# Each expert unit's down projection behind its own up projection, and both weight loads of an expert issued together, in a one-core diffusion step with 64 experts

## The chip, the cores and the metric

The kernel runs on one core of a Trainium2 chip as one launch. The metric is the device time of that core in microseconds (us), the median of several runs. Lower is better.

## The reference

One layer of a diffusion backbone over 128 context tokens and 256 latent tokens of width 1024, all in float32: a modulation, a mixer (attention heads and RWKV-7 scans), and a mixture of 64 experts with a shared expert. The change lies in the experts, of which the reference says:

```python
def expert(acc, e):
    wg, wu, wd, ge = e
    y = (jax.nn.silu(x2 @ wg) * (x2 @ wu)) @ wd
    return acc + ge[:, None] * y, None
routed, _ = lax.scan(expert, zeros, (expert_wg, expert_wu, expert_wd, gates.T))
shared = (jax.nn.silu(x2 @ shared_wg) * (x2 @ shared_wu)) @ shared_wd
```

Here `x2` holds the 384 normed tokens. Each token has 6 experts with a gate above zero. `wg` and `wu` are 1024 x 256, `wd` is 256 x 1024. All weights of the 64 experts are 201 MB.

## The kernel before, in words

The program is written by hand: each engine has its own list of instructions, and semaphores order them. Up to about 487 us it computes the mixer and the routing. The rest is the experts' part, 36 **steps** (`STEPS`, numbered from 0). Steps 0 to 2 are the shared expert on one tile of 128 tokens each. Steps 3 to 35 are the 33 **units** 0 to 32 of `UNITS`: a single (one expert, 128 rows of tokens), a pair (two experts, 64 rows each) or a triple (64, 32 and 32 rows). From step 9 to step 33 the units repeat as triple, single, pair; step 34 is a pair and step 35 a triple. Experts are sorted by their number of tokens at run time, and an expert's rank gives its place.

The experts are loaded in the order j = 0 to 63, each as an up load (`load_13`, L590, gate and up weights together, 2 MB) and a down load (`load_d`, L596, 1 MB). There are five slots in SBUF (`SLOT`). Load j goes into the slot that an earlier expert `HAD[j]` had: its up load waits for `gu_ps`, the up products of that expert's step, its down load for `dn_ps`, the down products of that step. All loads stand in one list on SP (L620 to L627), and a load that waits holds up all that stand behind it. The order there is: up load j, then down load j - 2. Each load first reads the expert's number into a register (L618).

A step n on TensorE (PE) is: `up_step(n)` (L2458: the products with gate and up weights, into a PSUM bank); `tokens_t(m+1)`, the transposes of the next unit's gathered tokens; `made`, products that build the token lists of a later unit; a `down_step` (L2492); and `hid_step(n)` (L2486), two transposes of the hidden rows. Between `up_step(n)` and `hid_step(n)` ScalarE (ACT) takes the silu (L1101) and VectorE (DVE) multiplies (L1582). After `hid_step(n)` ACT copies the transposed hidden rows (L1124), which the step's own down products need. In the kernel before, the `down_step` within step n is that of step n - 1:

```python
            for n in range(2, N_STEP):
                ...
                up_step(n)
                ...
                if n < N_STEP - 1:
                    down_step(n - 1)
                ...
                hid_step(n)
            down_step(N_STEP - 1)
```

DVE and ACT evict a down product, each one half (`out_half`, L1599 and L1117), scaled by the gates. GpSimd (POOL) gathers the tokens of a unit three units ahead (L752) and scatters a unit's rows to `expert_rows` in DRAM (L759); rows of a list that hold no token are dropped by the bounds check. Every third unit from 8 on (`IN_PLACE`: the pairs, and the last triple) isn't scattered: PE multiplies its rows by a matrix that DVE builds (`tokens_of`, L1733), six `piece` products in the up step two units later, and DVE adds them (L1743).

At the end step 35 has down products of step 34 first, then three products that bring sums into PSUM (`tokens_so_far`), then its own up products. When all scatters have landed, SP loads the scattered rows back (L654), and PE and DVE add them up (L1805), normalise and store.

Of the kernel before, what the change touches and what calls it, by code (L numbers as in the profile page):

```python
# [27 lines left out]
E_N = 64  # L28
# [8 lines left out]
N_STATIC, N_SINGLE, N_MID, N_SMALL = 4, 12, 32, 20  # L37
# [41 lines left out]
def places():  # L79


    left = [None] + [j for _, at in UNITS for j in at]
    slot, had, nth = list(range(N_STATIC)), [None] * N_STATIC, [0] * N_STATIC
    for j in range(N_STATIC, E_N):
        old = left[j - N_STATIC]
        slot.append(NSLOT - 1 if old is None else slot[old])
        had.append(old)
        nth.append(0 if old is None else nth[old] + 1)
    return slot, had, nth


SLOT, HAD, NTH = places()
# [13 lines left out]
N_STEP = len(STEPS)  # L106
STEP_OF = {m: n for n, (kind, m) in enumerate(STEPS) if kind == "E"}
S_LAST = STEPS.index(("S", 2))


def new_lists(n):
# [157 lines left out]
def program(nc, A, O):  # L269
    ctx = ExitStack()  # L270
    with ctx:
# [5 lines left out]
        def sem(name):  # L277
            if name not in names:
                names[name] = ctx.enter_context(nc.semaphore(name))
            return names[name]  # L280
# [198 lines left out]
        def unit_list(m):  # L479
            return lists[:, m, :] if m in LIST_OF else slist[:, UNITS[m][0][0], :]  # L480
# [14 lines left out]
        def _(sp):  # L495
# [96 lines left out]
            def load_d(j, e):  # L592
                k = SLOT[j]
                if HAD[j] is not None:
                    sp.wait_ge(sem("dn_ps"), STEP_OF[LOADS[HAD[j]][0]] + 1)
                sp.dma_start(slotd[k], A["wd"][e]).then_inc(sem(f"d_wd{k}"), 16)  # L596
# [18 lines left out]
            sp.wait_ge(sem("rank"), 6)  # L615
            sp.wait_ge(sem("gu_ps"), S_LAST + 1)
            def expert(j):
                return sp.value_load(expert_at[0:1, j:j + 1], min_val=0, max_val=E_N - 1)  # L618

            for j in range(N_STATIC, E_N):  # L620
                load_13(j, expert(j))
                if j == N_STATIC + 2:
                    sp.wait_ge(sem("dn_ps"), S_LAST + 1)
                if j - 2 >= N_STATIC:
                    load_d(j - 2, expert(j - 2))
            for j in range(E_N - 2, E_N):
                load_d(j, expert(j))  # L627
            sp.wait_ge(sem("xt2"), N_UNIT - 2)
            for s in range(2):
# [16 lines left out]
            for t in range(TT):  # L646
# [3 lines left out]
                for hf in range(2):  # L650
                    if hf:
                        sp.wait_ge(sem("dn_ps"), STEP_OF[unit] + 1)
                    n = slice(hf * TOP_K * D // 2, (hf + 1) * TOP_K * D // 2)
# [9 lines left out]
        def _(pool):  # L663
# [101 lines left out]
            gather(1)  # L765
            pool.wait_ge(sem("gu_ps"), S_LAST + 1)
            pool.memset(xg[2], 0.0).then_inc(sem("zero"), 1)
# [53 lines left out]
        def _(act):  # L821
# [288 lines left out]
            def out_half(n):  # L1110
                kind, m = STEPS[n]
                act.wait_ge(sem("dn_ps"), n + 1)
                if kind == "S":
                    act.activation(ysh[:, m, 512:1024], ps[:, 6, :], ACT.Copy).then_inc(sem("ya"), 1)
                    return
                rows_taken(act, m)
                act.activation(yb[m % 2][:, 512:1024], ps[:, 6, :], ACT.Copy,  # L1117
                               scale=unit_list(m)[:, 2:3].bitcast(F32)).then_inc(sem("ya"), 1)
# [12 lines left out]
            out_half(0)  # L1131
            for n in range(2, N_STEP):
                kind, m = STEPS[n]
                if n == N_STEP - 1:
                    out_half(n - 1)
                silu(n)
                if n == 2:
                    act.wait_ge(sem("rank"), 8)
                    act.activation(by_expert[:, 0:512], ps[:, 7, :], ACT.Copy)
                    act.activation(by_expert[0:64, 512:640], ps[0:64, 3, 0:P], ACT.Copy).then_inc(sem("rank"), 1)  # L1140
                if n == S_LAST:
                    tokens_t(0)
                elif m + 1 < N_UNIT:
                    tokens_t(m + 1)
                if n < N_STEP - 1:
                    out_half(n - 1)
                hidden_t(n)
            out_half(N_STEP - 1)
            act.wait_ge(sem("route"), 5)
            flag = act.value_load(flagi[0:1, 0:1], min_val=0, max_val=1)  # L1150
            with act.If(flag > 0):
                for b in range(3):
                    with act.Fori(0, E_N) as e:
                        n = e + b * E_N
# [27 lines left out]
        def _(dve):  # L1182
# [409 lines left out]
            def out_half(n):  # L1592
                kind, m = STEPS[n]
                dve.wait_ge(sem("dn_ps"), n + 1)
                if kind == "S":
                    dve.tensor_copy(ysh[:, m, 0:512], ps[:, 5, :]).then_inc(sem("yv"), 1)
                    return
                rows_taken(dve, m)
                dve.tensor_scalar(yb[m % 2][:, 0:512], ps[:, 5, :], unit_list(m)[:, 2:3].bitcast(F32), None,  # L1599
                                  ALU.mult).then_inc(sem("yv"), 1)  # L1600
# [126 lines left out]
            def tokens_of(m):  # L1727

                dve.wait_ge(sem("slist"), 2 + LIST_OF[m] + 1)
                if added(m) > 6:  # L1730
                    dve.wait_ge(sem("piece"), added(m) - 6)
                for t in range(TT):
                    ins = dve.tensor_scalar(tmat[:, t, :], iota1, lists[:, m, 3:4].bitcast(F32), -float(P * t),  # L1733
                                            ALU.subtract, ALU.is_equal)
                ins.then_inc(sem("tmat"), 1)
# [9 lines left out]
            for n in range(2, N_STEP):  # L1745
                kind, m = STEPS[n]
                if n - 2 > S_LAST and m - 2 in IN_PLACE:
                    for i in range(6):
                        add_piece(m - 2, i)
                if n == N_STEP - 1:  # L1750
                    out_half(n - 1)
                    hidden(n)
                    break
                hidden(n)
                if n == S_LAST:
                    tokens_t(0)
                elif m + 1 < N_UNIT:
                    tokens_t(m + 1)
                out_half(n - 1)
                if n == 2:  # L1760
                    by_load()
                begun = new_lists(n - 1) if n > 2 else ()
                for u in begun:
                    list_of(u, begun[-1])
                for u in new_lists(n):
                    slots_of(u)
                if kind == "E" and m - 1 in IN_PLACE:
                    tokens_of(m - 1)
            out_half(N_STEP - 1)
            dve.wait_ge(sem("route"), 5)  # L1770
            flag = dve.value_load(flagi[0:1, 0:1], min_val=0, max_val=1)
            with dve.If(flag > 0):
# [23 lines left out]
                for b in range(3):  # L1796
                    with dve.Fori(0, E_N) as e:
                        n = e + b * E_N
# [31 lines left out]
        def _(pe):  # L1830
# [661 lines left out]
            def down_step(n):  # L2492

                kind, m = STEPS[n]
                pe.wait_ge(sem("hta"), n + 1)
                if n:
                    pe.wait_ge(sem("yv"), n)
                    pe.wait_ge(sem("ya"), n)
                if kind == "S":
                    down(5, hidT[n % 2], sd(4), "dn_ps")  # L2500
                    return
                ranks, at = UNITS[m]
                for j in at:
                    pe.wait_ge(sem(f"d_wd{SLOT[j]}"), 16 * (NTH[j] + 1))
                if len(ranks) == 1:
                    down(5, hidT[n % 2], sd(SLOT[at[0]]), "dn_ps")
                    return
                for hf in range(2):
                    for c in range(2):
                        for i, r in parts_of(at):  # L2510
                            ins = mm(ps[r, 5 + hf, :], hidT[n % 2][:, c, r],
                                     sd(SLOT[at[i]])[:, c, hf * 512:(hf + 1) * 512], c == 0, c == 1)
                ins.then_inc(sem("dn_ps"), 1)
# [48 lines left out]
            for n in range(2, N_STEP):  # L2562
                kind, m = STEPS[n]
                if n == N_STEP - 1:
                    down_step(n - 1)
                    pe.wait_ge(sem("xtv"), N_UNIT)
                    pe.wait_ge(sem("xta"), N_UNIT)
                    tokens_so_far()
                up_step(n)
                if n == 2:  # L2570
                    experts_t()
                if n == S_LAST:
                    tokens_t(0)
                elif m + 1 < N_UNIT:
                    tokens_t(m + 1)
                begun = new_lists(n - 1) if n > 2 else ()
                for u in begun:
                    made(u, begun[0])
                if n < N_STEP - 1:
                    down_step(n - 1)  # L2580
                if n == 2:
                    by_load()
                hid_step(n)
            down_step(N_STEP - 1)
            pe.wait_ge(sem("route"), 5)
            flag = pe.value_load(flagi[0:1, 0:1], min_val=0, max_val=1)
            with pe.If(flag > 0):
                pe.wait_ge(sem("yv"), N_STEP)
                pe.wait_ge(sem("ya"), N_STEP)
                for b in range(3):  # L2590
                    with pe.Fori(0, E_N) as e:
                        n = e + b * E_N
# [123 lines left out]
```

## Time and profile before

| what | value |
|---|---|
| median of 3 runs | 1071.04 us (1069.72 to 1073.56) |
| the profiled execution | 1071.88 us, its span 1070.1 us |
| PE busy | 950.2 us, 89% of the span |
| DVE, ACT, POOL busy | 404.0, 219.4, 131.3 us |
| loads issued by SP | 280.19 MB, 64 up loads and 64 down loads among them |
| mean granted TensorE clock | 0.958 of full speed |

The page cuts the span into 40 slices of 26.8 us; the experts' part begins in slice 19. Idle time of an engine counts only where the chain of waits passes through it. The time between issue and landing of a load holds the time in which it stood behind other loads.

### The profile page before, as it was taken

How to read it: one execution, taken by the hardware profiler on the slowest of the kernel's cores; microseconds unless marked ns; L12 is line 12 of the kernel's file. 1: busy time of each engine (PE TensorE's matmuls, PEld its weight loads, DVE VectorE, ACT ScalarE, POOL GpSimd, SP SyncE). 2: the span in 40 equal slices, each digit the busy share in tenths (PEclk: the TensorE clock that was granted, in tenths of full speed). 3: DMA queues.
4: the chain of work that ended last, by engine and by line, in shares of the span. 5: the costliest groups of instructions: out<-in, count | busy, mean ns of one | idle time of the engine just before them, and what ended most of it. 6: DMA issues, size and time to landing. Idle time of an engine off the chain costs nothing.

```text
span 1070.1 us, 18173 instructions
## 1 busy us (share of the span) xinstructions
PE 950.2 (89%) x7350; PEld 497.2 (46%) x7350; DVE 404.0 (38%) x996; ACT 219.4 (21%) x457; POOL 131.3 (12%) x135
## 2 busy tenths in 40 slices
PE   4799998988999899999999969898898979897886
PEld 1364454556887774564544424343334434332222
DVE  1105486776363843553222222222222313131218
ACT  2211544233232221311111111110101111111012
POOL 0001003611051200010111110101101010101000
PEclk9899999999899999989999989999989999998999
DMA  9983549100312209182699999999999999999896
GB/s 368 393 305 114 184 175 337 58 1 2 92 47 81 81 4 338 55 365 102 225 375 411 422 422 385 422 395 424 401 409 372 425 410 413 375 413 413 332 346 249
DMA packets 46902, 298.06 MB, mean 279 GB/s; under 512 B 10820, under 2 KB 12612, under 8 KB 25936
## 3 DMA queue, kind: packets, MB, share of 16 engines
q1 hardware_dynamic: 38320, 280.19, 66.0%
q0 software_dynamic: 8496, 16.68, 4.2%
q8 instruction: 60, 0.98, 0.4%
q14 instruction: 26, 0.21, 0.1%
HBM read 294.33 MB, written 25.99 MB: 299 GB/s over the span
## 4 chain that ended last, share of the span: by engine, by line
PE 69%; DMA 16%; DVE 10%; issue 2%; ACT 1%; SPq 1%; DVEq 0%; ACTq 0%
PE ps L1834 63%; DMA arena<-in_w 13%; PE ps L1837 6%; DMA arena<-in_w_in 2%; DMA arena<-in_w_ada 1%; DVE arena L1250 1%; DVE arena L1733 0%; DVE arena L1516 0%; DVE arena L1479 0%; DVE arena L1813 0%; DVE arena L488 0%; DVE arena L1538 0%; DVE arena L1805 0%; DVE early L1815 0%; SPq L618 0%
## 5 line engine op out<-in xcount | busy, mean ns | idle before, releaser
L1834 PE MATMUL ps<-arena 64*64 64x32 f32 (+9 forms) x5966 | 728.7, 384 | 76.7 <-DMA arena<-in_w 43.7
L1834 PEld LDWEIGHTS ps<-arena 64*64 64x64 f32 (+4 forms) x5966 | 345.1, 149 | 394.1 <-issue 303.9
L1582 DVE TENSOR_TENSOR arena<-arena,ps 128x256 f32<-128x256 f32 x36 | 15.2, 422 | 220.7 <-ACT arena L1101 220.6
L1101 ACT ACTIVATE arena<-ps 128x256 f32<-128x256 f32 x36 | 13.8, 383 | 340.5 <-PE ps L1834 340.5
L1837 PEld LDWEIGHTS ps<-const,arena 128*128 128x128 f32 x486 | 61.4, 171 | 47.1 <-issue 38.7
L1837 PE MATMUL ps<-const,arena 128*128 128x128 f32 x486 | 78.2, 292 | 3.3 <-DVE arena L1582 1.0
L1743 DVE TENSOR_TENSOR arena<-arena,ps 128x512 f32<-128x512 f32 x51 | 35.1, 688 | 67.7 <-PE ps L1834 67.7
L1250 DVE SCALAR_TENSOR_TENSOR arena<-ps,col,arena 128x127 f32<-128x127 f32 (+1 forms) x60 | 24.9, 414 | 67.0 <-ACT arena L870 65.0
L1834 PE MATMUL ps<-arena,small 128*32 128x512 f32 x192 | 28.1, 676 | 15.9 <-DMA arena<-in_w_ada 15.9
L759 POOL DMA_INDIRECT expert_rows<-arena x12 | 12.5, 1044 | 228.4 <-DVE arena L1720 135.5
L1834 PE MATMUL ps<-modrow,arena 128*128 128x64 f32 (+1 forms) x96 | 33.9, 471 | 5.6 <-DVE arena L1733 4.1
L759 POOL DMA_INDIRECT expert_rows<-modrow,arena x12 | 12.3, 1028 | 211.1 <-DVE arena L1720 124.3
L1599 DVE TENSOR_SCALAR arena<-ps,arena 128x512 f32<-128x512 f32 x17 | 12.8, 751 | 58.9 <-PE ps L1834 58.9
L1834 PE MATMUL ps<-arena,early 64*128 64x384 f32 (+4 forms) x82 | 30.7, 508 | 4.6 <-DVE arena L1260 2.4
L1599 DVE TENSOR_SCALAR modrow<-ps,arena 128x512 f32<-128x512 f32 x16 | 12.0, 751 | 54.5 <-PE ps L1834 54.5
L1834 PE MATMUL ps<-arena,const 128*128 128x512 f32 (+4 forms) x144 | 31.8, 356 | 0.0
L488 POOL TENSOR_TENSOR arena<-arena 128x384 f32<-128x384 f32 x20 | 19.8, 1008 | 60.4 <-ACT arena L900 31.2
L1018 ACT ACTIVATE arena<-ps 128x512 f32<-128x512 f32 x36 | 21.4, 597 | 24.7 <-PE ps L1837 24.7
L1834 PEld LDWEIGHTS ps<-arena,const 128*128 128x128 f32 x144 | 21.3, 198 | 10.8 <-issue 10.4
L1589 DVE COPY arena<-ps 128x512 f32<-128x512 f32 x33 | 22.8, 691 | 6.0 <-PE ps L1837 5.4
L1834 PEld LDWEIGHTS ps<-modrow,arena 128*128 128x128 f32 x96 | 13.0, 192 | 25.7 <-DVE arena L1743 15.3
L711 POOL TENSOR_TENSOR arena<-arena,const 128x512 f32<-128x512 f32 x12 | 15.5, 1311 | 74.6 <-ACT arena L1012 74.6
(237 smaller groups left out, 677.0 us busy)
## 6 DMA issues: line engine op xcount, KB each, us to landing
arena<-in_w SPq DMA_DIRECT2D x64, 2048.0 KB, 18.0
arena<-in_wd SPq DMA_DIRECT2D x64, 1024.0 KB, 17.2
arena<-in_w_ada SPq DMA_DIRECT2D x24, 1024.0 KB, 6.5
expert_rows<-in_c_zero SPq DMA_DIRECT2D x1, 9216.0 KB, 35.9
arena<-expert_rows SPq DMA_DIRECT2D x6, 1536.0 KB, 15.7
arena<-in_w_in SPq DMA_DIRECT2D x3, 2048.0 KB, 20.7
arena<-in_w_out SPq DMA_DIRECT2D x8, 512.0 KB, 5.5
arena<-mod_scratch SPq DMA_DIRECT2D x7, 512.0 KB, 9.1
```

What stands on the lines that cost most here:

```text
L488: return eng.tensor_tensor(out.rearrange("p (b t) -> p b t", b=3), in0.rearrange("p (b t) -> p b t", b=3), in1, ALU.mult)
L711: pool.tensor_tensor(m, m, rep(cst(f"in{d}"), 4), ALU.mult).then_inc(sem("rk_m"), 1)
L759: pool.indirect_dma_start(out=yk_d, out_offset=bass.IndirectOffsetOnAxis(ap=unit_list(n)[:, 0:1], axis=0), in_=yb[n % 2], in_offset=None, ...
L1018: act.activation(Y[d].rearrange("p j h t -> p (j h t)"), ps[:, d, :], ACT.Copy).then_inc(sem("t_ev"), 1)
L1101: act.activation(sgl[n % 2], ps[:, 2 + n % 2, 0:FF], ACT.Silu).then_inc(sem("sg"), 1)
L1250: ins = dve.scalar_tensor_tensor(out=zs[:, j, a:e], in0=b[:, a + off:e + off], scalar=cc(m + j), in1=zs[:, j, a:e], op0=ALU.mult, op1=ALU.add)
L1582: dve.tensor_tensor(hid[n % 2], sgl[n % 2], ps[:, 2 + n % 2, FF:2 * FF], ALU.mult).then_inc(sem("hid"), 1)
L1589: dve.tensor_copy(xgT[m % 2][:, 0:4, :].rearrange("p c t -> p (c t)"), ps[:, 0, :]).then_inc(sem("xtv"), 1)
L1599: dve.tensor_scalar(yb[m % 2][:, 0:512], ps[:, 5, :], unit_list(m)[:, 2:3].bitcast(F32), None, ALU.mult).then_inc(sem("yv"), 1)
L1743: dve.tensor_tensor(y, y, ps[:, 7, :], ALU.add).then_inc(sem("added"), 1)
L1834: return pe.matmul(out, lhsT, rhs, start=start, stop=stop, skip_group_check=True)
L1837: return pe.transpose(out, in_, ident[0:n, 0:n])
```

## The change

From step 9 on a step's down products stand behind its own `hid_step`, no longer in the next step; step 8 (`FIRST_SHORT`) does the down products of step 7 and its own. The evictions on DVE and ACT move along; on DVE the eviction of step n now stands behind the building of the lists and of the matrix in step n. On SP the down load j now stands directly behind the up load j. The wait for the shared expert's last down products stands where the load's slot had no expert before it (`HAD[j]` is None, which is j = 4 alone).

```diff
+FIRST_SHORT = S_LAST + 6
...
             for j in range(N_STATIC, E_N):
                 load_13(j, expert(j))
-                if j == N_STATIC + 2:
+                if HAD[j] is None:
                     sp.wait_ge(sem("dn_ps"), S_LAST + 1)
-                if j - 2 >= N_STATIC:
-                    load_d(j - 2, expert(j - 2))
-            for j in range(E_N - 2, E_N):
                 load_d(j, expert(j))
...
-                if n == N_STEP - 1:
-                    out_half(n - 1)
                 silu(n)
...
-                if n < N_STEP - 1:
+                if n <= FIRST_SHORT:
                     out_half(n - 1)
                 hidden_t(n)
-            out_half(N_STEP - 1)
+                if n >= FIRST_SHORT:
+                    out_half(n)
...
                 if n == N_STEP - 1:
-                    down_step(n - 1)
                     pe.wait_ge(sem("xtv"), N_UNIT)
                     pe.wait_ge(sem("xta"), N_UNIT)
                     tokens_so_far()
...
-                if n < N_STEP - 1:
+                if n <= FIRST_SHORT:
                     down_step(n - 1)
                 if n == 2:
                     by_load()
                 hid_step(n)
-            down_step(N_STEP - 1)
+                if n >= FIRST_SHORT:
+                    down_step(n)
```

The first place is the list on SP at the loads of experts 5 and 6. `in_w` is an up load, `in_wd` a down load; TENSOR_LOAD and ISA read the expert's number. Before:

```order
L590 ISA [waits gu_ps]
L590 DMA arena<-in_w 128x4096
L618 TENSOR_LOAD early
L618 ISA x2
L590 ISA [waits gu_ps]
L590 DMA arena<-in_w 128x4096
L618 TENSOR_LOAD early [waits dn_ps]
L618 ISA x2
L596 ISA
L596 DMA arena<-in_wd 128x2048
```

With the change, from the up load of expert 4 on:

```order
L593 ISA
L593 DMA arena<-in_w 128x4096
L621 TENSOR_LOAD early [waits dn_ps]
L621 ISA x2
L599 ISA
L599 DMA arena<-in_wd 128x2048
L621 TENSOR_LOAD early
L621 ISA x2
L593 ISA [waits gu_ps]
L593 DMA arena<-in_w 128x4096
L621 TENSOR_LOAD early
L621 ISA x2
```

The up loads of experts 5 and 6 stood ahead of the first wait for down products; now that wait stands behind the up load of expert 4, and a further one behind each up load after it.

The second place is PE in steps 8 and 9. The rows with 128x512 x8 are the up products of a single, 32x512 x32 those of a triple, 64x512 x8, 128x512 x4 and 32x512 x16 the down products of a pair, a single and a triple; 128x128 x8 and x2 are the transposes of tokens and of hidden rows. Before:

```order
L1834 MATMUL ps<-arena 128x512 x8
L1837 MATMUL ps<-const,arena 128x128 x8
L1834 MATMUL ps<-arena,const 128x6 x3
L1834 MATMUL ps<-arena 64x512 x8
L1837 MATMUL ps<-const,arena 128x128 x2
L1834 MATMUL ps<-arena 32x512 x32
L1837 MATMUL ps<-const,arena 128x128 x8
L1834 MATMUL ps<-arena 128x9 x3
L1834 MATMUL ps<-arena 128x512 x4
L1837 MATMUL ps<-const,arena 128x128 x2
L1834 MATMUL ps<-arena 128x512 x8
```

With the change:

```order
L1835 MATMUL ps<-arena 128x512 x8
L1838 MATMUL ps<-const,arena 128x128 x8
L1835 MATMUL ps<-arena,const 128x6 x3
L1835 MATMUL ps<-arena 64x512 x8
L1838 MATMUL ps<-const,arena 128x128 x2
L1835 MATMUL ps<-arena 128x512 x4
L1835 MATMUL ps<-arena 32x512 x32
L1838 MATMUL ps<-const,arena 128x128 x8
L1835 MATMUL ps<-arena 128x9 x3
L1838 MATMUL ps<-const,arena 128x128 x2
L1835 MATMUL ps<-arena 32x512 x16
```

The single's four down products moved from step 9 to the end of step 8, ahead of the triple's up products, and between the lists and the hidden rows of step 9 nothing is left.

## Rows read from the trace of the kernel before

**Rows 1.** The page, parts 1 and 2: PE, and the DMA engines in 40 slices.
```profile
PE 950.2 (89%) x7350; PEld 497.2 (46%) x7350; DVE 404.0 (38%) x996; ACT 219.4 (21%) x457; POOL 131.3 (12%) x135
...
DMA  9983549100312209182699999999999999999896
GB/s 368 393 305 114 184 175 337 58 1 2 92 47 81 81 4 338 55 365 102 225 375 411 422 422 385 422 395 424 401 409 372 425 410 413 375 413 413 332 346 249
```

**Rows 2.** Busy time by stretches: stretch, its length, engines, PEclk, DMA share, GB/s.
```profile
core 0: us, PE busy (x) PEld busy (x) DVE busy (x) ACT busy (x) POOL busy (x), PEclk, DMA share, GB/s
624.00:928.00 304.00, 270.80 (x1368) 112.63 (x1368) 81.35 (x232) 34.94 (x72) 29.18 (x29) 0.97 0.98 404
690.00:700.00 10.00, 8.74 (x19) 3.35 (x20) 3.92 (x9) 0.00 (x0) 0.00 (x0) 1.00 1.00 424
810.00:820.00 10.00, 10.00 (x62) 3.94 (x50) 1.93 (x7) 1.43 (x4) 2.02 (x2) 1.00 0.81 312
530.00:540.00 10.00, 10.00 (x50) 4.57 (x47) 2.16 (x9) 0.98 (x2) 2.18 (x2) 1.00 0.69 236
540.00:560.00 20.00, 20.00 (x84) 8.81 (x84) 5.19 (x20) 2.90 (x6) 4.33 (x4) 1.00 1.00 420
```

**Rows 3.** The chain that ended last: start, length, what; four of its loads.
```profile
603.18 0.33 SPq L596
...
604.27 19.79 DMA arena<-in_w
...
659.70 14.76 DMA arena<-in_w
...
912.77 15.46 DMA arena<-in_w
...
969.83 26.33 DMA arena<-in_w
...
996.30 15.93 PE ps L1834 x44
```

**Rows 4.** Up loads of experts, by their line: time from issue to landing.
```profile
DMA to landing us min/median/max: 7.8/18.0/29.3
```

**Rows 5.** Waits of PE, 540 to 1015 us: total, times, longest.
```profile
PE ps L1834 <- DMA arena<-in_w: 43.7, 9, 8.3
PE ps L1834 <- DVE arena L1733: 8.2, 6, 1.4
```

**Rows 6.** SP in order of time: first loads of the list, and the last.
```profile
536.31 0.33 SPq L590 DMA_DIRECT2D arena<-in_w  x1
537.40 0.33 SPq L596 DMA_DIRECT2D arena<-in_wd  x1
538.48 0.33 SPq L590 DMA_DIRECT2D arena<-in_w  x1
...
996.32 0.33 SPq L590 DMA_DIRECT2D arena<-in_w  x1
1017.09 2.51 SPq L596 DMA_DIRECT2D arena<-in_wd  x3
```

**Rows 7.** PE in order of time, steps 4 to 7: idle before in brackets.
```profile
537.05 4.27 PE L1834 MATMUL ps<-arena 128*128 128x6 f32 x14
...
549.79 3.65 PE L1834 MATMUL ps<-arena 128*64 128x512 f32 x16
...
553.81 7.09 PE L1834 MATMUL ps<-arena 128*64 128x512 f32 x32
560.83 1.16 PE L1837 MATMUL ps<-const,adarow 128*128 128x128 f32 x8
```

**Rows 8.** PE in order of time, steps 34 and 35.
```profile
1017.97 3.65 PE L1834 MATMUL ps<-arena 128*64 128x512 f32 x16 [0.64 <-ACT arena L1124]
1021.55 2.84 PE L1834 MATMUL ps<-arena,const 128*128 128x512 f32 x6
1024.32 7.07 PE L1834 MATMUL ps<-arena 128*32 128x512 f32 x64
1032.36 0.51 PE L1837 MATMUL ps<-const,arena 128*128 128x128 f32 x2 [0.96 <-DVE arena L1582]
1033.33 3.64 PE L1834 MATMUL ps<-arena 128*32 128x512 f32 x32 [0.47 <-ACT arena L1124]
```

**Rows 9.** PE in step 34's up products: a pair's two products, then a piece.
```profile
999.96 1.08 PE L1834 MATMUL ps<-arena 128*64 128x512 f32 x4
1000.97 1.12 PE L1834 MATMUL ps<-modrow,arena 128*128 128x512 f32 x2
1002.03 1.08 PE L1834 MATMUL ps<-arena 128*64 128x512 f32 x4
```

More of the change, by code:

```diff
@@ L1750, in _ @@
                 if n == N_STEP - 1:
-                    out_half(n - 1)
                     hidden(n)
@@ L1758, in _ @@
                     tokens_t(m + 1)
-                out_half(n - 1)
+                if n <= FIRST_SHORT:
+                    out_half(n - 1)
                 if n == 2:
@@ L1768, in _ @@
                     tokens_of(m - 1)
+                if n >= FIRST_SHORT:
+                    out_half(n)
             out_half(N_STEP - 1)
@@ L2578, in _ @@
                     made(u, begun[0])
-                if n < N_STEP - 1:
+                if n <= FIRST_SHORT:
                     down_step(n - 1)
@@ L2583, in _ @@
                 hid_step(n)
-            down_step(N_STEP - 1)
+                if n >= FIRST_SHORT:
+                    down_step(n)
             pe.wait_ge(sem("route"), 5)
```

## The prediction, made before the changed kernel ran

> **What bounds the kernel now.** I read the page first, then the stretches, then the chain that ended last. The page has PE busy for 89% of the span, which looks like the bound, and its DMA row stands at 9 from slice 22 to slice 38 [rows 1]. So two resources are nearly full, and the stage must tell which of them sets the pace.
>
> From 624 to 928 us the units repeat as triple, single, pair. PE is busy for 270.8 of these 304 us and idle for 33 [rows 2]. Over the whole experts' part it waits 43.7 us in 9 waits for up loads, and in 6 waits 8.2 us for the matrices that DVE builds [rows 5]. In the chain each repeat ends with an up load, the last of the triple's three: they land at 604.27 + 19.79 = 624.06, at 674.46, and, six repeats after the first, at 928.23 [rows 3]. That is (928.23 - 624.06) / 6 = 50.7 us for a repeat.
>
> What must the DMA engines move in 50.7 us? Six experts of 2048 + 1024 KB are 18.9 MB; three gathers and two scatters of 128 rows of 4 KB are 2.6 MB if every row is moved. 21.5 MB in 50.7 us are 424 GB/s, and 424 GB/s is what a stretch moves whose DMA share is 1.00 [rows 2]. So the load stream has no room: a repeat takes as long as its bytes. The 404 GB/s over the 304 us [rows 2] are lower because rows without a token are dropped; I take it that some engines of the 16 still carry nearly all their rows, and a load has landed only when the slowest has. An up load alone lands after 7.8 us, the median one after 18.0 [rows 4]: 10 us of queue stand ahead of it. At 424 GB/s an up load is 4.9 us of stream, a down load 2.5, a gather or scatter 1.2. The sum below is therefore made in stream time.
>
> **The change, part by part.**
>
> *PE's order.* Each down product from step 8 to 35, 28 of them, now waits for its own hidden rows. The two places where that shows today are 0.64 and 0.47 us [rows 8], so 28 x 0.55 = 15 us of new idle PE time. The other wait, for silu and multiplication, is 0.96 us where nothing covers it [rows 8]; in steps 9 to 34 the transposes, 1.16 us [rows 7], cover it: nothing. Removed: DVE builds the matrix before the down products are over, so most of the 8.2 us of waits for it [rows 5] goes. Net 7 us more PE idle time in 27 steps, under the 43.7 us that PE waits for loads anyway: nothing on the path. If that cover were gone, it would cost the 7 us.
>
> *SP's order, where the stream starts.* Today up load 7 goes out at 536.31 and up load 8 at 538.48 [rows 6], and from 540 on the DMA share is 1.00, against 0.69 in the 10 us before [rows 2]: the stream is full from about 538.5 and stays so. With the change up load 7 stands behind down load 6, which waits for step 4's down products, over at 541.3, and up load 8 behind down load 7, which waits for step 5's, over at 553.4 [rows 7]. At 1.1 us an issue up load 8 leaves at 554.7, 16 us later. Between 541.5 and 553.5 the stream has down load 6, up load 7, a gather and a scatter, 9.8 us of work, and runs dry. When down load 7 refills it (at about 555.8, from 553.6 and the 2.2 us by which a load starts after its issue, my estimate from 7.8 less 4.9 and the landing), today's stream has carried 17.3 us: up loads 7 and 8, down loads 5 and 6, a gather and a scatter, 4.9 + 4.9 + 2.5 + 2.5 + 2.4 = 17.2. The new one has carried all of this but up load 8. So the stream is **4.9 us late**, and what is lost in a full stream isn't won back. Bounds: 0 if the stream has room later, and 7 if step 7, whose up load 7 would land some 1 us before PE wants it at 553.81 [rows 7], is held up by 1 or 2 us. I take 5.
>
> *The middle.* Per repeat nothing changes in the bytes. The queue must not run dry: after a triple's down products three slots are free, 22 us of loads, and the next slots come some 19 us later with the single. That is thin but enough; the single's up load also leaves earlier. Nothing on the path, and 3 us a repeat if it ran dry.
>
> *The end.* Today the last up load is issued at 996.32 and the last three down loads at 1017.09 [rows 6], after everything else. Up load 60 landed at 969.83 + 26.33 = 996.16 [rows 3]; behind it come down load 58, up load 61, down load 59, up load 62, down load 60, up load 63: 3 x 7.4 = 22.2, so the last up load lands at 1018.4. PE starts step 35's up products only at 1024.32 [rows 8], 5.9 us later. With the change each up load has two more down loads ahead of it, 4.9 us, since down loads 61 and 62 move ahead of up load 63. Up load 60 lands at 996.16 + 5 + 4.9 = 1006.1. From there PE has: step 34's up products, 15.9 us as now [rows 3], or 14.2 at the full clock (six pairs and pieces of 2.07 us [rows 9] and two rows of a pair's products of 0.9); transposes 1.2; hidden rows 0.5; wait 0.6; down products 3.65; the sums 2.84 [rows 8]. That is 23 to 24.7 us, so 1029.1 to 1030.8. The last up load lands at 1018.4 + 5 + 4.9, and 1.2 for the scatter of step 33, now issued before it: 1029.5. Step 35 starts at 1029.1 to 1030.8 in place of 1024.32, 4.8 to 6.5 us late. The last scatter follows the down products of step 34 and moves by as much. All after that (step 35, rows loaded back, sums, store) is the same work in the same order.
>
> *Sum.* +5 for the start, +4.9 for the order in the stream, less what the old end wasted between up load and use: **+5.5 us**. The profiled execution took 1071.88 us, 1.8 over its span and 0.8 over the median of the runs; the same shift on the median gives 1071.04 + 5.5 = **1076.5 us**. About 0.3%, 3.2 us, is what a measurement of this kernel tells from no change.
>
> By the Trainium skill, *DMA: Bandwidth & Descriptors*, section *Where 436 GB/s comes from*, the ports allow 435 GB/s; by it a repeat could take 49.4 us, 1.3 less than it does, and over eight repeats the sum would be 10 us lower, at 1066. No 10 us stretch listed here is above 424, and I hold to the row.
>
> **The rivals.**
>
> *Faster: SP's list holds the triple up, not the stream.* In the chain the triple's last up load is issued at 604.27, right behind a down load (603.18) that waited for down products [rows 3]. With the change it leaves some 5 us earlier against the work before it, straight after the single's up products. It decides if the stream has room in the middle. For it: the share falls to 0.81 at 312 GB/s between 810 and 820 [rows 2]. Against it: the loads in question land 14.8 to 19.8 us after issue [rows 3], not 7.8. The most that it can give is the room, (424 - 404) / 424 x 304 = 14 us, and some 3 in the last repeats; with the late start 1071 - 17 + 5 = 1059. In this case the PE waits shrink. Chance 0.14.
>
> *No difference: the late start is made up.* If a third of that room can be used, the 5 us are won back in the dips, and the end loses nothing more, since step 35 used its up load 5.9 us after landing. 1068 to 1074. Chance 0.19.
>
> *Much slower: PE becomes the bound.* Then the 15 us of new waits show, or the queue runs dry once a repeat, 8 x 3 us on top. PE's work in a repeat would have to pass 50.7; it is 45.1 now (270.8 / 6) [rows 2], and 0.5 more with the net of the waits. 1084 to 1095. Chance 0.07.
>
> **How the numbers follow.** The forecast, a full stream that starts late, has 0.60, and 1073.5 to 1080 for itself (start 2 to 8). With the rivals: slower 0.66, same 0.20, faster 0.14. A range that leaves out less than 2 in 10 takes in no difference, the nearer half of the faster case and the beginning of the slowest: 1066 to 1084.
>
> **What would show it.** Right: the landings of the triples' last up loads still 50.7 us apart, and the first of them some 10 to 12 us after 624; a dry stretch of DMA between 540 and 556, up load 8 issued near 554.7; PE starting the last step's up products near 1030; a wait of about 0.5 us ahead of each down product; the waits for matrices gone; PE's waits for up loads about as large as now. Wrong: repeats clearly under 50 us, or a stream at 424 GB/s from end to end with an earlier end (then SP's list was the bound); repeats above 52 us, or PE waiting for its own hidden rows in the chain (then PE was).

## The result, and the profile after

The changed kernel takes **1087.67 us** (median of 3 runs, 1084.76 to 1091.18) against 1071.04 before: ratio 1.0174, 95% interval 1.0135 to 1.0214, which is 14.5 to 22.9 us. It is slower, as forecast, but by 16.6 us in the medians where 5.5 were forecast, and outside the range. The profiled execution's span is 1085.9 us (before 1070.1).

The page of the kernel after, parts 1 and 2, which answers to [rows 1]:

```profile
PE 955.9 (88%) x7350; PEld 499.3 (46%) x7350; DVE 403.7 (37%) x996; ACT 221.8 (20%) x457; POOL 131.1 (12%) x135
...
DMA  9982549000303127372579999999999999999985
GB/s 371 392 310 89 194 178 340 30 1 3 124 14 121 40 58 292 114 307 78 203 298 413 424 426 395 421 424 370 404 415 423 370 420 378 422 377 427 368 327 216
```

PE works no more than 6 us longer, and the DMA row is again a wall of 9s, which begins one slice later (slice 22, counted from 1, in place of 21). What differs first stands ahead of the wall: slices 20 and 21, which moved 225 and 375 GB/s before move 203 and 298 now. The same can be read in the busy time by stretches after, in the columns of [rows 2]:

```profile
645.00:950.00 305.00, 272.27 (x1368) 111.88 (x1368) 81.08 (x232) 36.92 (x72) 30.22 (x30) 0.96 0.99 404
700.00:710.00 10.00, 9.53 (x73) 4.21 (x66) 3.60 (x13) 2.05 (x4) 0.22 (x1) 1.00 1.01 426
527.10:536.40 9.30, 9.24 (x29) 6.50 (x30) 0.69 (x1) 0.60 (x1) 0.00 (x0) 0.61 0.01 2
540.00:560.00 20.00, 20.00 (x84) 9.90 (x82) 4.40 (x14) 2.92 (x6) 2.66 (x3) 1.00 0.81 313
```

The first two lines say that six repeats are what they were: 272 us of PE work in 305 us, at 404 GB/s, with 426 GB/s where the stream is full. The last two are new: from 540 to 560 us the DMA engines have a share of 0.81 in place of 1.00, and from 527 to 536 they stand still while PE has a granted clock of 0.61, that is, part of the stretch at the lower of its two levels. The chain that ended last shows what came before:

```profile
516.44 10.67 DMA arena<-h_scratch,arena
...
610.98 34.63 DMA arena<-in_w
...
657.10 0.39 ACT arena L1124
...
927.25 23.07 DMA arena<-in_w
...
1019.57 20.43 DMA arena<-in_w
```

The triples' last up loads land at 645.61 (624.06 before, [rows 3]) and, six repeats later, at 950.32: 50.8 us a repeat, as before, and an up load takes 18.3 us in the median from issue to landing (18.0 in [rows 4]). But the first of the triples' loads is 21.5 us late. The line of ACT is its copy of the hidden rows, for which a triple's down products wait; the account of the prediction comes back to it. The last line is the last up load of all: it lands at 1040.00, and step 35 now waits for it, where it began at 1024.32 without a wait before [rows 8]. The first line was nowhere in the chain before: a **gather** on POOL, the tokens of unit 2. SP and PE in order of time after show both its ends; SP first (down load 4, up load 5, and later up load 8, which answers to [rows 6]):

```profile
515.26 0.33 SPq L599 DMA_DIRECT2D arena<-in_wd  x1
516.35 0.33 SPq L593 DMA_DIRECT2D arena<-in_w  x1
...
562.34 0.33 SPq L593 DMA_DIRECT2D arena<-in_w  x1
```

PE after, step 4, the first line of step 5 and that of step 35's up products (idle time before in brackets):

```profile
514.57 7.03 PE L1835 MATMUL ps<-arena 128*128 128x512 f32 x16
527.15 1.97 PE L1838 MATMUL ps<-const,arena 128*128 128x128 f32 x8 [5.56 <-DMA arena<-h_scratch,arena]
528.92 1.28 PE L1835 MATMUL ps<-arena 128*128 128x9 f32 x6
530.06 1.42 PE L1835 MATMUL ps<-arena,const 128*128 128x3 f32 x6
531.34 5.15 PE L1835 MATMUL ps<-arena 128*128 128x512 f32 x8
...
536.65 7.09 PE L1835 MATMUL ps<-arena 128*64 128x512 f32 x32
...
1040.13 7.07 PE L1835 MATMUL ps<-arena 128*32 128x512 f32 x64 [1.22 <-DMA arena<-in_w]
```

The same stretch of steps 4 and 5 before, which the rows ahead of the prediction don't hold: PE, then SP, then POOL's gather, then the DMA traffic from 517.5 to 519 us with the gather's time to landing:

```profile
516.19 7.03 PE L1834 MATMUL ps<-arena 128*128 128x512 f32 x16
523.06 1.05 PE L1837 MATMUL ps<-const,arena 128*128 128x128 f32 x8
523.94 0.74 PE L1834 MATMUL ps<-arena 128*128 128x9 f32 x6
524.53 0.81 PE L1834 MATMUL ps<-arena,const 128*128 128x3 f32 x6
525.20 3.68 PE L1834 MATMUL ps<-arena 128*128 128x512 f32 x8
...
529.04 7.09 PE L1834 MATMUL ps<-arena 128*64 128x512 f32 x32
```

```profile
510.65 13.08 SPq L590 DMA_DIRECT2D arena<-in_w  x2
```

```profile
518.06 1.00 POOL L752 DMA_INDIRECT arena<-h_scratch,arena  x1 [22.29 <-DVE arena L1720]
```

```profile
q1 hardware_dynamic: 8, 0.00, 0.3%
...
arena<-h_scratch,arena POOLq DMA_INDIRECT x1, 4.1
```

Read them side by side. Before, up load 5 goes out at 510.65, as soon as its slot is free, and is over when the gather starts at 518.06: the queue q1, which carries SP's loads, moves 0.00 MB there. The gather lands after 4.1 us, at 522.2, and PE wants it at 523.06: **0.9 us to spare**. After, up load 5 stands behind down load 4, which waits for down products that end at 514.5, and goes out at 516.35, 0.1 us ahead of the gather at 516.44. Now the gather takes 10.7 us. PE waits 5.56 us, and the four groups after the wait take 1.97, 1.28, 1.42 and 5.15 us in place of 1.05, 0.74, 0.81 and 3.68: 3.5 us more at the lower clock. From the start of step 2's up products to that of step 5's were 41.4 us before (487.62 to 529.04) and are 50.7 after (485.99 to 536.65): +9.2, which 5.6 + 3.5 account for.

From the start of step 5 to the end of the span it is 541.1 us before and 549.2 after: +8.2, and all of it is there when step 35 starts (495.3 us after step 5 before, 503.5 after). With the +9.2 that is 17.4 us; the spans differ by 15.8, since the part up to step 2 happened to be 1.6 us shorter in the profile after.

PE's waits from 540 to 1030 us after, which answer to [rows 5]:

```profile
PE ps L1835 <- DMA arena<-in_w: 43.0, 9, 11.8
PE ps L1835 <- ACT arena L1124: 12.8, 26, 0.6
```

### The profile page after: what moved, and what is told of

The parts are those of the page before. It is cut to its first block, busy times and chain, and to the rows that moved or that the text cites. A ratio compares the mean times of both kernels' runs of the same rounds, so it can differ in the third digit from the quotient of the medians.

```text
span 1085.9 us, 18173 instructions
## 1 busy us (share of the span) xinstructions
PE 955.9 (88%) x7350; PEld 499.3 (46%) x7350; DVE 403.7 (37%) x996; ACT 221.8 (20%) x457; POOL 131.1 (12%) x135
## 4 chain that ended last, share of the span: by engine, by line
PE 63%; DMA 24%; DVE 9%; issue 2%; ACT 2%; SPq 1%; DVEq 0%; ACTq 0%
PE ps L1835 58%; DMA arena<-in_w 20%; PE ps L1838 5%; DMA arena<-in_w_in 2%; DMA arena<-h_scratch,arena 1%; DMA arena<-in_w_ada 1%; DVE arena L1249 1%; DVE arena L1478 1%; DVE arena L491 1%; DVE arena L1515 0%; DVE arena L1814 0%; DVE arena L1537 0%; ACT arena L1124 0%; DVE arena L1806 0%; DVE early L1816 0%
## 5 line engine op out<-in xcount | busy, mean ns | idle before, releaser
L1835 PE MATMUL ps<-arena 64*64 64x32 f32 (+11 forms) x5966 | 732.0, 385 | 86.8 <-DMA arena<-in_w 44.2
L1835 PEld LDWEIGHTS ps<-arena 64*64 64x64 f32 (+4 forms) x5966 | 348.8, 149 | 426.9 <-issue 326.7
L1835 PE MATMUL ps<-arena,small 128*32 128x512 f32 x192 | 29.1, 697 | 14.5 <-DMA arena<-in_w_ada 14.4
L759 POOL DMA_INDIRECT expert_rows<-arena x12 | 12.5, 1044 | 222.4 <-DVE arena L1598 159.9
L1018 ACT ACTIVATE arena<-ps 128x512 f32<-128x512 f32 x36 | 21.4, 597 | 24.4 <-PE ps L1838 24.4
L1117 ACT ACTIVATE arena<-ps,arena 128x512 f32<-128x512 f32 x17 | 11.7, 688 | 66.7 <-PE ps L1835 66.7
L1107 ACT ACTIVATE arena<-ps 128x512 f32<-128x512 f32 x33 | 19.7, 597 | 26.6 <-PE ps L1838 26.4
## 6 DMA issues: line engine op xcount, KB each, us to landing
arena<-in_w SPq DMA_DIRECT2D x64, 2048.0 KB, 18.3
```

The source lines that it names most:

```text
L759: pool.indirect_dma_start(out=yk_d, out_offset=bass.IndirectOffsetOnAxis(ap=unit_list(n)[:, 0:1], axis=0), in_=yb[n % 2], in_offset=None, ...
L1018: act.activation(Y[d].rearrange("p j h t -> p (j h t)"), ps[:, d, :], ACT.Copy).then_inc(sem("t_ev"), 1)
L1107: act.activation(xgT[m % 2][:, 4:8, :].rearrange("p c t -> p (c t)"), ps[:, 1, :], ACT.Copy).then_inc(sem("xta"), 1)
L1835: return pe.matmul(out, lhsT, rhs, start=start, stop=stop, skip_group_check=True)
```

## The experiments

Two theories stood at the start. **Mine after the result:** three separate terms add up, the gather that meets up load 5 (some 9 us), the late start of the load stream (4.9), and the order of loads with two more down loads ahead of each up load (the rest); PE's new order costs nothing by itself. **The rival:** PE's order with its 28 waits is what costs, and the loads follow from it. Where an interval is given, the difference in us is worked out from the ratio; the medians can give one that is 1 to 2 us off. In the diffs below "old list" is SP's list before, "new list" the changed one.

**E1: PE's order alone.** The changed order of PE, DVE and ACT, with the old list:

```diff
-                if HAD[j] is None:
+                if j == N_STATIC + 2:
                     sp.wait_ge(sem("dn_ps"), S_LAST + 1)
+                if j - 2 >= N_STATIC:
+                    load_d(j - 2, expert(j - 2))
+            for j in range(E_N - 2, E_N):
                 load_d(j, expert(j))
```

> The changed order on TensorE, VectorE and ScalarE, with the old list of loads. Theory (the load stream is full, and the changed list starts it later and puts more ahead of the last up load): the 12.8 us that TensorE now waits for its own hidden rows hide under its waits for loads, so the time is that of before or a little less, since step 35 no longer has two down products ahead of it: 1066 to 1072. Triples' last up loads land 50.7 us apart, the first near 624. Rival 1 (the new waits ahead of the down products are on the path): 1083 to 1088, as with the whole change.

Measured: 1076.34 us, ratio 1.0062 (1.0037 to 1.0086). Both expectations missed. PE's order by itself costs some 6 us with the old list, not 16.6. PE's waits from 480 to 1030 us in E1:

```profile
PE ps L1838 <- DMA arena<-in_wd: 42.4, 9, 9.2
```

PE now waits mainly for **down** loads; one wait for an up load, of 2.6 us, is left. In the old list down load j stands behind up load j + 2; with the changed order PE wants it one step sooner, and waits while up loads of later experts pass ahead of it. PE's order needs a list that brings the down loads earlier.

**E2: the change with the old start.** As after, but with the old list up to up load 13, and up and down loads together from there:

```diff
                 load_13(j, expert(j))
-                if HAD[j] is None:
+                if j == N_STATIC + 2:
                     sp.wait_ge(sem("dn_ps"), S_LAST + 1)
-                load_d(j, expert(j))
+                if N_STATIC + 2 <= j < 13:
+                    load_d(j - 2, expert(j - 2))
+                if j >= 13:
+                    for i in range(j - 2 if j == 13 else j, j + 1):
+                        load_d(i, expert(i))
```

> The change, but with the old list up to the up load of expert 13 and up and down load together only from there. Theory: the start of the stream is as before; what is left is two down loads more (4.9 us) ahead of each later up load, which the old end had to spare between the last up load's landing and its use: 1068 to 1075; first triple's wait ends near 629 (624 with the old list). Rival 2 (up and down load together cost in every repeat, because an up load waits behind a down load for down products): repeats longer than 50.7 us and 1080 or more. Rival 1: 1083 to 1088.

Measured: 1073.81 us, ratio 1.0036 (1.0017 to 1.0054), so +2 to +6 us. All 28 waits for own hidden rows are there, 13.9 us in sum, and the list is the new one for 51 of its 60 experts; both together cost under 6 us. The greater part of the loss sits in the start of the list, ahead of expert 13. PE in steps 5 and 35 of E2:

```profile
521.66 7.09 PE L1839 MATMUL ps<-arena 128*64 128x512 f32 x32
...
1019.08 7.07 PE L1839 MATMUL ps<-arena 128*32 128x512 f32 x64 [1.23 <-DMA arena<-in_w]
```

Step 35 starts 497.4 us after step 5, 2.1 us later than before. The first triple's last up load lands 8.6 us later than before, counted from step 5, where some 5 were expected.

**E3: up load 5 first.** As after, but with up load 5 ahead of the wait and of down load 4:

```diff
+            load_13(N_STATIC, expert(N_STATIC))
             for j in range(N_STATIC, E_N):
-                load_13(j, expert(j))
-                if HAD[j] is None:
+                if j == N_STATIC:
+                    load_13(j + 1, expert(j + 1))
                     sp.wait_ge(sem("dn_ps"), S_LAST + 1)
+                elif j > N_STATIC + 1:
+                    load_13(j, expert(j))
                 load_d(j, expert(j))
```

> The change with one load moved: the up load of expert 5 goes ahead of the wait for the shared expert's down products, so that it has landed when the gather for unit 2 is issued. Theory: the gather meets one down load of 1 MB in place of 3 MB, TensorE's wait for it in step 4 falls from 5.6 us to 2 or less, without the slow clock behind it; 8 of the 16.6 us go: 1077 to 1081. Rivals 1 and 2: no change, 1084 to 1090.

Measured: 1078.50 us, ratio 1.0080 (1.0060 to 1.0100), 9.2 below after in the medians (10 by the ratios). Down load 4 still goes out 1.2 us ahead of the gather, which lands after 4.7 us; PE in step 4 of E3 doesn't wait:

```profile
520.27 1.04 PE L1841 MATMUL ps<-const,arena 128*128 128x128 f32 x8
```

So down load 4 alone doesn't hold the gather up; it takes up load 5 behind it. Whether up load 5 alone would do it was not run. Between E3 and E2 lies the list from there to up load 13, and with it the start of the stream: 1078.50 - 1073.81 = 4.7 us, with an uncertainty of some 3.

**E4: the meeting alone.** The kernel before with up load 5 behind down load 4, and everything from up load 7 on as before:

```diff
-                if j == N_STATIC + 2:
+                if j == N_STATIC:
                     sp.wait_ge(sem("dn_ps"), S_LAST + 1)
-                if j - 2 >= N_STATIC:
+                    load_d(j, expert(j))
+                if j - 2 > N_STATIC:
                     load_d(j - 2, expert(j - 2))
```

> The kernel before, with the first loads of the list alone in the changed order: up load 4, the wait, down load 4, up loads 5 and 6, then as before. Theory: the gather for unit 2 stands behind 3 MB of loads and lands some 6 us late, TensorE waits for it in step 4, and the whole stream starts later by that and by the slow clock behind it, 8 to 9 us: 1077 to 1081. If only what the stream carries counts, and not when TensorE frees the slots: 1070 to 1072.

Measured: 1080.96 us, ratio 1.0088 (1.0058 to 1.0117): +9.4 (+6.2 to +12.5) with PE's old order and all but the first few loads in the old order. PE in step 4 of E4 shows the wait and the same longer groups behind it:

```profile
533.02 1.97 PE L1838 MATMUL ps<-const,arena 128*128 128x128 f32 x8 [5.90 <-DMA arena<-h_scratch,arena]
```

The profiled execution is E4's longest, 1086.15 us: in it step 3's up products also took 10.04 us in place of 7.11, at a granted clock of 0.71, which the meeting doesn't explain. What tells the meeting from the late start of the stream are the bytes moved from the start of step 2 to 60 us after the start of step 5. Before, after, E3 and E4 (before 487.62 to 589.04, the others from and to the same steps):

```profile
DMA packets 3976, 29.36 MB, mean 289 GB/s; under 512 B 1203, under 2 KB 1203, under 8 KB 1923
...
DMA packets 3684, 26.69 MB, mean 241 GB/s; under 512 B 1103, under 2 KB 1103, under 8 KB 1773
...
DMA packets 3695, 26.77 MB, mean 264 GB/s; under 512 B 1107, under 2 KB 1107, under 8 KB 1778
...
DMA packets 3975, 29.37 MB, mean 257 GB/s; under 512 B 1204, under 2 KB 1204, under 8 KB 1923
```

After is 2.67 MB short, 6.3 us at 424 GB/s. E3, without the meeting, is as short; E4, with the meeting alone, is not short at all. So these are two separate terms.

**E5: the new list alone.** PE, DVE and ACT as before, SP as after:

```diff
-                if j == N_STATIC + 2:
+                if HAD[j] is None:
                     sp.wait_ge(sem("dn_ps"), S_LAST + 1)
-                if j - 2 >= N_STATIC:
-                    load_d(j - 2, expert(j - 2))
-            for j in range(E_N - 2, E_N):
                 load_d(j, expert(j))
```

> The kernel before with the changed order of loads alone; every engine keeps its old order of work. Theory (each half of the change needs the other): an expert's down load waits until the down products that last read its slot are done; in the old order these stand behind the next unit's up products, and with the changed list the up load of a later expert stands behind that down load, so that the up loads for a unit go out only when the unit ahead has begun, and PE waits for them each time: 1115 to 1150 us, with PE's load waits far over 100 us in all. Rival (the changed list costs only what it costs at the start, the gather that waits and the late start of the stream, some 9 and 5 us): 1083 to 1090 us.

Measured: 1216.17 us, ratio 1.1362 (1.1291 to 1.1432), +146 us; PE waits 168 us for up loads. The direction is the theory's and the size is beyond it. The chain that ended last in E5, three of its loads:

```profile
621.68 24.58 DMA arena<-in_w
...
687.32 24.82 DMA arena<-in_w
...
752.75 24.67 DMA arena<-in_w
```

They land 65.9 and 65.3 us apart, in place of 50.7. SP in E5 shows why: the load of 687.32 stands in one burst with four others behind a down load that waited for PE's down products until 681.85, and PE then waits until it has landed at 712.14:

```profile
681.85 0.33 SPq L596 DMA_DIRECT2D arena<-in_wd  x1
...
687.32 0.33 SPq L590 DMA_DIRECT2D arena<-in_w  x1
```

**E6: half the down bytes.** The kernel before, with smaller down loads from the fifteenth expert on:

```diff
-                sp.dma_start(slotd[k], A["wd"][e]).then_inc(sem(f"d_wd{k}"), 16)
+                n = 2 * D if j < 14 else D
+                sp.dma_start(slotd[k][:, 0:n], A["wd"][e][:, 0:n]).then_inc(sem(f"d_wd{k}"), 16)
```

> The kernel before, whose down loads of the experts from the fifteenth on bring only half of their columns (512 KB in place of 1024 KB); it leaves out half of these experts' down weights. Everything else, orders and waits too, is as before. Theory (the bytes of the loads bound the expert part from step 8 on, a repeat of triple, single and pair takes 50.7 us because it brings 15 loads and the gathers' rows at 424 GB/s): the repeat falls to what PE itself needs, 45 to 47 us, and the time to 1030 to 1050 us. Rival (the order and the waits of the list of loads bound it, not the bytes): the repeat stays within 1.5 us of 50.7, and the time over 1058 us.

Measured: 1028.49 us, ratio 0.9608 (0.9547 to 0.9670), 42 us less, 1.5 us under the range of the theory. SP in E6, the same up load of two repeats that lie six apart:

```profile
633.16 0.33 SPq L590 DMA_DIRECT2D arena<-in_w  x1
...
904.43 0.33 SPq L590 DMA_DIRECT2D arena<-in_w  x1
```

(904.43 - 633.16) / 6 = 45.2 us a repeat, in the theory's 45 to 47. Bytes bound the middle, not the list, and with fewer bytes the repeat is 5.5 us shorter, and PE is busy for 97% of it. (A repeat holds 12 loads, six up and six down, not the 15 of the expectation.) The busy time of E6 over these six repeats:

```profile
633.00:904.00 271.00, 262.74 (x1368) 110.03 (x1368) 81.33 (x232) 34.93 (x72) 30.23 (x30) 1.00 0.93 375
```

The same number of matmuls takes PE 262.7 us at a granted clock of 1.00, where it took 270.8 at 0.97 [rows 2]. So PE's own work is 43.8 us a repeat here, and that 45.2 is nearly the 45.1 of [rows 2] is luck. PE waits 12.5 us for loads in all in E6 against 43.7 before [rows 5], and its clock stays up in these repeats.

**E7: down load 5 early.** The kernel before, with down load 5 right behind down load 4, ahead of up load 7:

```diff
                 if j == N_STATIC + 2:
                     sp.wait_ge(sem("dn_ps"), S_LAST + 1)
-                if j - 2 >= N_STATIC:
+                    load_d(j - 2, expert(j - 2))
+                    load_d(j - 1, expert(j - 1))
+                if j - 2 >= N_STATIC + 2:
                     load_d(j - 2, expert(j - 2))
```

> The kernel before with down load 5 issued right behind down load 4, ahead of up load 7, so that it goes out when its slot is free and not behind an up load whose slot comes free some 8 us later; all else as before. Theory (the stream of loads is full from about 538 us on and what stands ahead of that moment sets the end): 1024 KB, 2.5 us at 424 GB/s, move into time in which the DMA engines stand idle, so the time falls by 2 to 3 us, to 1066.5 to 1069.5. Rival (the start of the stream does not carry through to the end, slack eats it): within 1 us of before.

Measured: 1068.54 us (12 runs), ratio 0.9969 (0.9942 to 0.9995), -3.3 us with an interval from -6.2 to -0.5; the medians differ by 1.4 (1069.98 to 1068.54). The busy time of E7 from 530 to 540 us, where [rows 2] have a share of 0.69 at 236 GB/s:

```profile
530.00:540.00 10.00, 10.00 (x48) 4.54 (x45) 2.00 (x8) 0.98 (x2) 2.18 (x2) 1.00 0.91 339
```

1 MB more in these 10 us is one down load. The time moves the theory's way, and its 2.5 us lie within the interval; so does part of the rival's 1 us. That the start of the stream carries through to the end is likely by this run and by E3 against E2, but E7 alone doesn't prove it.

**E8: a list made for the new order.** The changed order of PE with the old start and down load 5 early up to expert 13, then for each unit all up loads and then all down loads:

```diff
+            starts = {at[0]: at for _, at in UNITS if at[0] >= 14}
...
+            for first in sorted(starts):
+                for j in starts[first]:
+                    load_13(j, expert(j))
+                for j in starts[first]:
+                    load_d(j, expert(j))
```

> The changed order of PE, DVE and ACT (down products right behind their own up products) with a list of loads made for it: the old list with down load 5 early up to expert 13, and from the fifteenth expert on for each unit all of its up loads and then all of its down loads. Theory (three terms make the change slower: the gather behind two loads, the late start of the stream, and the down loads ahead of a unit's later up loads; this list has none of the three): 1064 to 1071 us, so no slower than before and faster by 2 to 3 us if the earlier start carries through. Rival (the changed order of PE itself costs some microseconds by its waits for the hidden rows, 28 of 0.5 us): 1073 to 1080 us.

Measured: 1068.06 us (12 runs), ratio 0.9981 (0.9957 to 1.0005): not to be told from before, 5.7 us below E2 and 19.6 below after. PE's waits from 540 to 1015 us in E8:

```profile
PE ps L1846 <- DMA arena<-in_w: 33.0, 11, 4.3
PE ps L1846 <- ACT arena L1135: 12.8, 26, 0.6
```

The 26 waits for own hidden rows in this stretch are all there, and waits for up loads are 10.7 us shorter [rows 5]: the one has taken the place of the other. With a list that suits it PE's new order costs nothing that these runs can tell, so it isn't what makes the change slow, as the rival at the top has it. It gains nothing either: E7, with PE's old order and the same early down load, is as fast. E7 and E8 are both some 19 us faster than the change as made. Only E7's interval lies below 1.

## Why the prediction was wrong, and where it was right

*The step that failed* is "SP's order, where the stream starts", which put its bounds at 0 to 7 us. It began its account at up load 7 and 536 us. The changed list differs from up load 5 on, at 510 us: that stood in the text on the change, and no term was made of it, since the account begins where the stream is full. How full the stream is was not the point there. A small transfer with 0.9 us to spare met a 2 MB load: the +9.2 of the profiles, +9.4 in E4 where nothing else is changed, and -9.2 in E3 where it is undone. That the three agree so closely is partly luck, with intervals of 2 to 4 us either way. No rival held this term either. With it, the forecast would have been 1071.0 + 5.5 + 9.2 = 1085.7. Together with the late start, 6.3 us in bytes, the beginning of the list cost some 15.5 us and not 0 to 7.

*The late start of the stream*, taken as 4.9, was right in its mechanism and somewhat low. Up load 8 was to leave at 554.7; it leaves at 562.34, which is 554.7 once the 7.6 us by which the profile after runs late at step 5 (536.65 against 529.04) are taken off. DMA runs short where it was to, share 0.81. In bytes the stream is 6.3 us late (the rows under E4); by time E3 against E2 gives 4.7. The 2.2 us by which a load was to start after its issue came with a landing time that no row gives: in the profile after, down load 4, issued at 515.26, moves its first bytes 0.9 us later.

*The order and the end* were put at +4.9 in the stream, and nearly all of it absorbed by the old end's slack of 5.9 us, so +0.5 net. E2 has this term, together with PE's order: +3.9 by its ratio (1.8 to 5.8), and 2.1 us at the start of step 35. Mechanism right, size low. In the profile of after the last up load lands at 1040.0; the prediction's 1029.5 and the 7.6 make 1037.1. The 2.9 us that are missing are about what these two terms lack: 6.3 in place of 4.9, and 2.1 in place of 0.5. Together they are 8.4 us, and the profile after loses 8.2 behind step 5. The excess is there early: less the 7.6, the first triple's last up load lands 13.9 us after 624, where 10 to 12 were forecast. Why the order costs 2.1 and not 0.5 stays open. E8, whose list has a unit's up loads ahead of all its down loads, is 5.7 below E2; part of that is its early down load, which is worth 1.4 to 3.3 in E7, and the rest isn't clear of noise.

*The middle* was right: 50.8 us a repeat, no dry queue (share 0.99), and E6 confirms from the other side that it is bytes that bound it. By the Trainium skill, *DMA: Bandwidth & Descriptors*, section *Where 436 GB/s comes from*, the ports' ceiling is 435 GB/s. The trace agrees with it as a ceiling: the slices of the page after reach 427, and shorter ones of 11.5 us, from 540 to 1000 us, reach 435 twice in 40. But a whole repeat doesn't run at it (404 GB/s over six), and the estimate worked out from it, 1066, is not what came. A small slip without effect: the wall of 9s in [rows 1] runs from slice 21 to slice 37, not from 22 to 38.

*PE's order* was right: 15 us of new waits were forecast and 13.9 are there in E2; the waits for matrices are gone from the middle; and E8 shows no cost of it that can be told from noise. One sign that the prediction had named for being wrong does appear: the chain of after holds PE waiting for its own hidden rows, as at 657.10, once in each repeat. The chain passes there because a triple's last up load is issued when PE's up products free its slot; the load then takes 20 us and more to land, and the repeat is no longer for the wait (50.8 us against 50.7). "PE becomes the bound" is refuted, though E6 puts that bound just 5.5 us a repeat away.

*Faster, and no difference,* both needed a stream with room to make up lost time. The repeat of 50.8 us and E3 against E2 speak against it, and E7, more weakly, too.

## What to carry to other kernels

When a list of transfers is reordered, follow each load that leaves at another time to the small transfers that leave beside it, also where the DMA engines look idle: here a gather with 0.9 us to spare cost 9.2 us, more than the 2.67 MB by which the stream started late. In a stage bound by loads, an order is judged by when the stream becomes full and by what stands ahead of the load that is waited for next; 13 us more of waits on the engine that has slack cost nothing in E8. The order of loads has to fit the order of work: PE's new order cost 6 to 7 us with the old list, 16.6 with the list as made and nothing that could be told with E8's, and the new list under the old order of work cost 146.

## What the hardware showed that was not expected

The gather for unit 2 took 10.7 us beside the loads and 4.1 without them, though it moves only some 0.3 MB. The DMA traffic of after from 518 to 520, from 520 to 522 and from 522 to 524 us (queue, kind: packets, MB, share of the 16 engines):

```profile
q1 hardware_dynamic: 96, 0.78, 97.9%
...
q1 hardware_dynamic: 39, 0.64, 81.3%
q0 software_dynamic: 17, 0.07, 9.1%
...
q1 hardware_dynamic: 42, 0.69, 83.9%
q0 software_dynamic: 40, 0.16, 19.9%
```

q1 carries the loads, q0 the gathers. Issued at 516.44, the gather moves nothing until 520; before, it was issued at 518.06 and moved 0.05 MB by 520. From 522 to 524 the load and the gather moved 42 and 40 packets, one for one; but a packet of the load holds 0.69 MB / 42 = 16 KB and one of the gather 4 KB, so the gather gets a fifth of the bytes. By the Trainium skill, *DMA: Bandwidth & Descriptors*, section *Queues, rings and completion order*, an engine takes turns among its queues packet by packet; the trace agrees in these 2 us, with 42 to 40. Why the gather starts late stays open.

The wait itself was 5.56 us, and the lower clock behind it, 0.61 on average over 9.3 us, added another 3.5. This wait of TensorE cost 1.6 times its length.
